# State space output and S5 gate projections in plain fp32 instead of split fp32r

## What was changed

The S5 gate units and the state space output units become `WHOLE`. The S5 activation is written once, in fp32, and used by TensorE as it is. The normalised state space output is scaled into one fp32 tile `hT32`, half of it by ScalarE and half by VectorE. The first load of the experts' query weights shares its place with `hT32` and is issued after the first output projection unit instead of the first state space unit. Semaphore counts (`hi_made`, `hT_ready`) follow from this.

```diff
@@ -77,7 +77,7 @@
 SLOTS = 8
 ROW = 2 * D
 
-WHOLE = [*range(U_UQKVX, U_GAB), *range(U_WO, UNITS)]
+WHOLE = [*range(U_UQKVX, U_GAB), *range(U_GLU, UNITS)]
 SPLIT = UNITS - len(WHOLE)
 
 
@@ -234,8 +234,9 @@
 
         ms_ready, root_ready = sig("ms_ready", 4, 1), sig("root_ready", 4, 1)
         xn_ready = sig("xn_ready", 8, 2)
-        xT_full, hi_made, hT_ready = sig("xT_full", 16, 4), sig("hi_made", 10, 2), sig("hT_ready", 8, 2)
+        xT_full, hi_made, hT_ready = sig("xT_full", 16, 4), sig("hi_made", 6, 2), sig("hT_ready", 4, 2)
         hT32_late = sig("hT32_late", 2)
+        hs_tile0, hs_tile1 = sig("hs_tile0", 2), sig("hs_tile1", 2)
         hx_tile0, hx_tile1 = sig("hx_tile0", 2), sig("hx_tile1", 2)
 
         tile_done = sig("tile_done", 7)
@@ -256,7 +257,7 @@
         phi_ready, frac_ready, trig_ready = sig("phi_ready", 4), sig("frac_ready", 4), sig("trig_ready", 4)
         bu_full, bu_read, state_ready, y_full = sig("bu_full", 4), sig("bu_read", 4), sig("state_ready", 4), sig("y_full", 4)
         tmp_free = sig("tmp_free", 1)
-        ys5_pre, ys5_gelu, ys5_ready = sig("ys5_pre", 4), sig("ys5_gelu", 1), sig("ys5_ready", 1)
+        ys5_pre, ys5_gelu = sig("ys5_pre", 4), sig("ys5_gelu", 1)
 
         conv_ready, silu_ready = sig("conv_ready", 2), sig("silu_ready", 2)
         dt_full, dt_arg, dt_exp, dt_one, dt_log, ad_ready = (sig(n, 1) for n in (
@@ -316,6 +317,7 @@
 
                         sp.wait_ge(xn_ready.sem, xn_ready.at(L, 4))
                         sp.dma_start(gnat, gffn_d[L].partition_broadcast(P)).then_inc(gnat_in.sem, 16)
+                    if n == U_WO:
                         sp.dma_start(wq, wq_d[L * PH].rearrange("p (k c) -> p k c", k=TT)).then_inc(wq_in.sem, 16)
                 with sp.Fori(1, PH) as h:
                     sp.wait_ge(wq_lo.sem, wq_lo.at(L, h))
@@ -388,7 +390,7 @@
                 into_tiles(Cr, pr("cre"), 1.0)
                 into_tiles(Ci, pr("cim"), -1.0).then_inc(frames_ready.sem, 1)
                 pool.drain()
-                weights_lo(U_GAB, U_WO)
+                weights_lo(U_GAB, U_GLU)
                 gathers(L, 0, True)
                 with pool.Fori(1, PH) as h:
                     gathers(L, h, False)
@@ -446,7 +448,7 @@
             hT, bT, wT = (h_hi, h_lo), (b_hi, b_lo), (hT32,)
             ALLP = slice(None)
 
-            xT = (hx32,)
+            xT, sT = (hx32,), (hT32,)
 
             def tile_T(out, w, i, kts, src, k0=0, ready=None):
 
@@ -455,6 +457,9 @@
                         if src is wT:
                             pe.wait_ge(hi_made.sem, at(hi_made, kt // 4 + 1))
                             pe.wait_ge(hT32_late.sem, at(hT32_late, kt // 4 + 1))
+                        elif src is sT:
+                            pe.wait_ge(hs_tile0.sem, at(hs_tile0, kt // 4 + 1))
+                            pe.wait_ge(hs_tile1.sem, at(hs_tile1, kt // 4 + 1))
                         elif src is xT:
                             pe.wait_ge(hx_tile0.sem, at(hx_tile0, kt // 4 + 1))
                             pe.wait_ge(hx_tile1.sem, at(hx_tile1, kt // 4 + 1))
@@ -474,11 +479,11 @@
                     tile_T(out[:, i * SEQ:(i + 1) * SEQ], unit(n + i), 0, KT, src,
                            ready=ready if i == 0 else None).then_inc(unit_used.sem, 1)
 
-            def narrow_T(j, n, k0):
+            def narrow_T(j, n, src):
 
                 out, w = job(j), unit(n)
                 for i in range(2):
-                    m = tile_T(out[:, i * SEQ:(i + 1) * SEQ], w, i, 4, bT, k0)
+                    m = tile_T(out[:, i * SEQ:(i + 1) * SEQ], w, i, 4, src)
                 m.then_inc(unit_used.sem, 1)
 
             def rows_N(bank, n, units, kts, cols, src, before=None):
@@ -542,7 +547,7 @@
                     pe.wait_ge(wq_lo.sem, wq_lo.at(L, h + 1))
                 for kt in range(KT):
                     if first and half == 0 and kt % 4 == 0:
-                        pe.wait_ge(hT_ready.sem, hT_ready.at(L, 6 + kt // 2))
+                        pe.wait_ge(hT_ready.sem, hT_ready.at(L, 2 + kt // 2))
                     q = slice(kt * SEQ + half * P, kt * SEQ + (half + 1) * P)
                     m = product(PJ[0][:, half * SEQ:(half + 1) * SEQ], (wq_h[:, q], wq_l[:, q]),
                                 (h_hi[:, kt, :], h_lo[:, kt, :]), kt == 0, kt == KT - 1)
@@ -754,10 +759,10 @@
                                          xdec[:, g * HALF:(g + 1) * HALF], start=True, stop=True)
                 m.then_inc(s0_full.sem, 1)
                 for i in range(2):
-                    narrow_T(J_ATTN + i, U_ATTN + i, 0)
+                    narrow_T(J_ATTN + i, U_ATTN + i, bT)
                 ssd_decays(1)
                 for i in range(2, 4):
-                    narrow_T(J_ATTN + i, U_ATTN + i, 0)
+                    narrow_T(J_ATTN + i, U_ATTN + i, bT)
                 for n in range(4):
                     columns_T(J_GC + n, U_GC + 2 * n, hT)
                 ssd_diagonal(1)
@@ -767,15 +772,15 @@
                                          start=True, stop=True)
                 m.then_inc(yo_full.sem, 1)
 
-                pe.wait_ge(ys5_ready.sem, ys5_ready.at(L, 1))
+                pe.wait_ge(ys5_gelu.sem, ys5_gelu.at(L, 1))
                 for i in range(4):
-                    narrow_T(J_GLU + i, U_GLU + i, 4)
+                    narrow_T(J_GLU + i, U_GLU + i, (uT,))
                 transposes(lambda k: xn_ready.at(L, 2 + k), xT_full)
                 for i in range(4, 8):
-                    narrow_T(J_GLU + i, U_GLU + i, 4)
+                    narrow_T(J_GLU + i, U_GLU + i, (uT,))
 
                 for i in range(4):
-                    columns_T(J_SSD + i, U_SSD + 2 * i, hT, ready=0 if i == 0 else None)
+                    columns_T(J_SSD + i, U_SSD + 2 * i, sT, ready=0 if i == 0 else None)
                 def merged(v, tt):
                     if tt == 0:
                         pe.wait_ge(merged_ready.sem, merged_ready.at(L, v + 1))
@@ -904,7 +909,7 @@
 
                 def weights_hi(upto):
 
-                    for n in range(max(made[0], U_GAB), min(upto, U_WO)):
+                    for n in range(max(made[0], U_GAB), min(upto, U_GLU)):
                         act.wait_ge(unit_in[n % RING].sem, unit_in[n % RING].at(L, 16 * (n // RING + 1)))
                         if n >= RING:
                             act.wait_ge(unit_used.sem, unit_used.at(L, n - RING + 1))
@@ -981,8 +986,6 @@
                 evac(J_Z + 1, zhalf[:, 1, :])
 
                 act.wait_ge(ys5_pre.sem, ys5_pre.at(L, 4))
-                A(b_hi[:, 4:8, :], uT[:, :, :], ACT.Gelu_apprx_tanh)
-                act.drain()
                 A(uT[:, :, :], uT[:, :, :], ACT.Gelu_apprx_tanh).then_inc(ys5_gelu.sem, 1)
                 act.wait_ge(h_split.sem, h_split.at(L, 1))
                 evac(J_Z + 2, zs[:, 0, HALF:D], ACT.Silu)
@@ -1046,7 +1049,13 @@
                     if i == 0:
                         norm_root(ms_ready.at(L, 2), 1)
                     if i == 1:
-                        norm_hi(lambda k: xT_full.at(L, 4 + k), pr("g_ssd"))
+                        for half in range(2):
+                            act.wait_ge(xT_full.sem, xT_full.at(L, 4 + 2 * half + 1))
+                            for k in range(4):
+                                kt = 4 * half + k
+                                m = A(hT32[:, kt, 0:P], M[half][:, k * P:(k + 1) * P], ACT.Copy,
+                                      scale=pr("g_ssd")[:, kt:kt + 1])
+                            m.then_inc(hs_tile0.sem, 1)
                 weights_hi(U_XQ)
                 act.wait_ge(unit_used.sem, unit_used.at(L, U_WO))
                 peer_hi(0)
@@ -1071,7 +1080,7 @@
                         act.wait_ge(pTx_full.sem, pTx_full.at(L, 2 * tt + kb + 1))
                         A(pTx[:, tt, :, :].rearrange("p h k -> p (h k)")[:, kb * HALF:(kb + 1) * HALF],
                           M[(4, 0)[tt] + kb][:, :], ACT.Copy).then_inc(pTx_ready.sem, 1)
-                assert made[0] == U_WO
+                assert made[0] == U_GLU
 
 
                 def query_out(h):
@@ -1560,9 +1569,6 @@
                                M[4][:, :].rearrange("p (j t) -> p j t", j=4)).then_inc(oT_ready.sem, 1)
 
 
-                dve.wait_ge(ys5_gelu.sem, ys5_gelu.at(L, 1))
-                TTn(b_lo[:, 4:8, :], uT[:, :, :], b_hi[:, 4:8, :].bitcast(F32), ALU.subtract).then_inc(ys5_ready.sem, 1)
-
                 dve.wait_ge(dt_full.sem, dt_full.at(L, 1))
                 dt4 = M[5][:, 0:64].rearrange("p (t a h) -> p t a h", t=TT, a=2)
                 TTn(dts, dt4[:, :, 0, :], bc(pr("dtb"), 1, [P, TT, 16]), ALU.add)
@@ -1661,7 +1667,12 @@
                 norm_rows(zs, root_ready.at(L, 2))
                 s5_branch(1)
                 for half in range(2):
-                    norm_T(lambda k: hi_made.at(L, 2 + k), pr("g_ssd"), (half,))
+                    dve.wait_ge(xT_full.sem, xT_full.at(L, 4 + 2 * half + 2))
+                    for k in range(4):
```

(6 more changed lines are left out.)

## The program it belongs to

```python
for i in range(DEPTH):
    ...
    branch_a = sliding_window_attention(q, k, v, attn_sinks[i]) @ w_attn_out[i]
    ys5 = jax.nn.gelu(s5_mixer(s5_u, ...))                                        # 256 x 512
    branch_b = (ys5 @ s5_glu_a[i]) * jax.nn.sigmoid(ys5 @ s5_glu_b[i])            # 512 x 1024 each
    branch_c = ssd_mixer(ssd_z, ssd_xbc, ssd_dt, ..., ssd_norm[i]) @ w_ssd_out[i] # 1024 x 1024
    g = jax.nn.sigmoid(gates.reshape(b, l, N_BRANCH, D_MODEL))
    merged = g[:, :, 0] * branch_a + g[:, :, 1] * branch_b + g[:, :, 2] * branch_c
    x = x + merged @ w_o[i]
    x = x + memory_cross_attention(...)
    x = x + peer_ffn(...)
```

## Where the time went without the edit

| | before |
|---|---|
| median of 3 runs | 2157.22 us (2155.61 to 2159.67) |
| profiled execution: time, span | 2155.25 us, 2153.3 us |
| TensorE matmul busy, share of span | 1813.9 us, 84% |
| VectorE | 1485.4 us, 69% |
| ScalarE | 946.6 us, 44% |
| GpSimd | 844.6 us, 39% |
| GpSimd making `w_lo` (L374), 88 units | 231.0 us |
| ScalarE making `w_hi` (L911), 88 units | 92.3 us |

### Its profile

How to read it: one execution, slowest core, us unless ns; L and a number is a source line. 1 busy time by engine, 2 the same in 40 slices (tenths; PEclk the granted TensorE clock), 3 DMA queues, 4 the chain that set the end, 5 groups by cost and what they waited for, 6 DMA issues and landing times.

```text
span 2153.3 us, 25857 instructions
## 1 busy us (share of the span) xinstructions
PE 1813.9 (84%) x7346; PEld 1073.1 (50%) x7346; DVE 1485.4 (69%) x3102; ACT 946.6 (44%) x2317; POOL 844.6 (39%) x622
## 2 busy tenths in 40 slices
PE   7999998488788788787989999974888888888876
PEld 6859995244344344242568699843344343343322
DVE  6894363677877877867768835546777777778765
ACT  4447442244444444444445464322454454444443
POOL 1016750144444444444400176502444344344452
PEclk9999999699999999999999999997999999999999
DMA  5344543399999999999933344525999999999997
GB/s 200 117 148 129 155 148 98 159 420 421 421 422 422 422 422 422 422 422 421 391 100 109 128 157 128 168 70 213 420 421 422 422 422 422 422 422 422 422 422 292
DMA packets 103426, 655.92 MB, mean 305 GB/s; under 512 B 11440, under 2 KB 11440, under 8 KB 35504
## 3 DMA queue, kind: packets, MB, share of 16 engines
q0 software_dynamic: 73728, 536.90, 60.0%
q1 hardware_dynamic: 29616, 117.98, 16.3%
HBM read 652.74 MB, written 2.10 MB: 304 GB/s over the span
## 4 chain that ended last, share of the span: by engine, by line
PE 40%; DMA 22%; DVE 21%; ACT 5%; issue 5%; DVEq 4%; POOL 2%; ACTq 1%; POOLq 0%; SPq 0%
DMA arena<-in_table,idx 22%; PE psum L569 15%; PE psum L406 6%; DVE psum L1358 5%; PE psum L407 5%; PE psum L408 5%; PE psum L409 5%; DVE arena L1549 1%; POOL arena L355 1%; PE psum L419 1%; ACT gates L1102 1%; DVE xn L1153 1%; DVE arena L1516 1%; ACTq L1089 1%; ACT small L1099 1%
## 5 line engine op out<-in xcount | busy, mean ns | idle before, releaser
L569 PE MATMUL psum<-arena,gates 128*128 128x512 f32 x2048 | 1003.8, 636 | 263.1 <-ACT gates L1102 262.9
L355 POOL DMA_INDIRECT arena<-in_table,idx x512 | 602.7, 1177 | 900.7 <-PE psum L569 608.7
L1358 DVE CUSTOM_DVE_ANT_0 psum<-arena,xn 128x1024 f32<-128x1024 f32 x512 | 631.4, 1233 | 288.6 <-DMA arena<-in_table,idx 257.2
L569 PEld LDWEIGHTS psum<-arena,gates 128*128 128x128 f32 x2048 | 386.3, 200 | 847.9 <-ACT gates L1102 484.4
L374 POOL TENSOR_TENSOR w_lo<-ring,w_hi 128x1024 fp32r<-128x1024 f32 x88 | 231.0, 2644 | 313.3 <-ACT w_hi L911 312.8
L1097 ACT ACTIVATE small<-small 128x1 f32<-128x1 f32 x512 | 102.7, 201 | 553.7 <-DVE small L1358 553.3
L407 PE MATMUL psum<-h_hi,w_hi 128*128 128x256 f32 x768 | 230.3, 300 | 2.2 <-POOL w_lo L374 1.7
L1102 ACT ACTIVATE gates<-const,small 128x128 f32<-128x128 f32 x512 | 205.6, 402 | 37.1 <-PE psum L569 2.0
L409 PE MATMUL psum<-h_hi,w_lo 128*128 128x256 f32 x768 | 217.3, 283 | 0.0
L408 PE MATMUL psum<-h_lo,w_hi 128*128 128x256 f32 x768 | 217.3, 283 | 0.0
L1099 ACT ACTIVATE small<-small 128x1 f32<-128x1 f32 x512 | 150.7, 294 | 35.4 <-issue 0.4
(11 more groups left out here) (309 smaller groups left out, 2034.1 us busy)
## 6 DMA issues: line engine op xcount, KB each, us to landing
ring<-in_units SPq DMA_DIRECT2D x176, 512.0 KB, 3.5
zs<-in_wq SPq DMA_DIRECT2D x16, 1024.0 KB, 8.9
arena<-in_table,idx POOLq DMA_INDIRECT x512, 12.9
par<-in_par SPq DMA_DIRECT2D x2, 799.0 KB, 6.4
arena<-in_mem SPq DMA_DIRECT2D x1, 1024.0 KB, 6.6
x<-in_x SPq DMA_DIRECT2D x1, 1024.0 KB, 8.6
memT_scratch<-arena SPq DMA_DIRECT2D x1, 1024.0 KB, 4.1
uT<-in_g_ffn SPq DMA_DIRECT2D x2, 512.0 KB, 5.2
```

Of the source, the lines that this page charges most:

```text
L355: pool.indirect_dma_start(out=rows[:, k % SLOTS, :], out_offset=None, in_=table_d, in_offset=bass.IndirectOffsetOnAxis(ap=idx[:, tt, k:k + ...
L569: m = nc.tensor.matmul(M[2 * tt + half][:, :], diag[:, k % 4, :], rows[:, k % SLOTS, D + half * HALF:D + (half + 1) * HALF], start=(first ...
L1358: V.tensor_tensor_reduce(out=junk, in0=rows[:, s, 0:D], in1=xn[:, tt, :], scale=1.0, scalar=0.0, op0=ALU.mult, op1=ALU.add, accum_out=act_ ...
```

## On the chip

About level: a run takes 0.28% more time than it did.

| | before | changed |
|---|---|---|
| median of 20 runs | 2158.9 us (2155.6 to 2161.9) | 2166.5 us (2159.3 to 2172.2) |
| ratio | | 1.0028, 95% interval 1.0019 to 1.0037 |
| span of the profiled execution | 2153.3 us | 2165.0 us |

The ratio is 6.0 us of 2158.9 (4.1 to 8.0). The times of the changed kernel lie in three groups: nine from 2159.3 to 2160.8, eight from 2166.4 to 2167.3, three from 2171.4 to 2172.2. The kernel before shows no such groups. The changed kernel's median falls into the middle group, so the medians are 7.6 us apart, while the means are 5.9 us apart, close to the ratio. The profiled execution belongs to the middle group too, so the two spans must not be subtracted as if they were the result.

The account below looks back on a forecast made before the run. TensorE was taken as the bound from the transposes to the output projection. 6.6 - 1.7 - 1.2 = 3.7 us more per layer, 7.4 in both, less half the old order's losses, about 6 us: 2163 us, range 2156 to 2169.

Parts of the forecast that it names:

- TensorE is the bound there: From the end of the transposes to the output projection, TensorE never pauses; a split product starts every 0.36 us.
- the durations of pipelined matmul records must not be added: In TensorE's dense stretch, the 0.28 us of each record overlap, so summed durations mislead; distances of starts give the price.
- Twelve units of eight products behind the transposes: Four gate units and eight state space units: 12 x 0.55 = 6.6 us more before the output projection starts.
- these losses at 1 to 2 us a layer: Short stretches of lower TensorE clock and one late low part cost the old order this; half was let go.
- The first four S5 gate units hidden in TensorE's wait of 3.2 us: Before the transposes, four dearer gate units' 2.2 us fit into TensorE's 3.21 us wait for the normalised rows.
- the transposes 1.7 us sooner: Per layer, transposes done about 1.7 us sooner, as VectorE's addition no longer runs beside GpSimd's low parts.
- The subtraction for the activation's low part: VectorE's 1.23 us for the activation's low part is on the chain of waits and goes: 1.2 us less per layer.
- The late load of the query weights: Put later, the load still has the rest of the output projection to land in.
- the weight loads that wait for a unit's use: Weight loads now wait for a unit's use, but four ring places leave about 10 us.
- a term of 2.4 us: The activation's low part off the chain of waits, 1.2 us less a layer, expected as 2.4 us in both layers.

Follow-up runs that it names:

- second trace: The changed kernel run again unedited, beside the kernel before: median 2163.4 us against 2158.1, ratio 1.0029; span of this trace 2158.2 us.

## Afterwards

### Why the prediction was right, and the step of it that fell

The main cause of the 6.0 us by which the changed kernel is slower is the price of a product on TensorE, in a stretch where nothing but TensorE counts. A plain fp32 product of 128 x 256 takes 0.432 us, three fp32r matmuls for the same product 0.36 us. With 16 products more a layer on the same data the stretch grew by 6.9 us with plain products and by 5.5 us with split ones. In this stretch, from the end of the state space's own matmuls to the start of the output projection, the change adds 3.8 us in the first layer (53.2 to 57.0) and 3.4 in the second (53.6 to 57.0), 7.2 together, and these numbers are the same in two traces whose spans differ by 6.8 us.

Point by point:

- That TensorE is the bound there, and that the durations of pipelined matmul records must not be added, held. By the mean durations on the page of the profile, 300 + 283 + 283 ns against two records of 383 ns, a plain product looks cheaper; by the starts it is dearer. The Trainium skill, "FP8 and Floating Point Precision", section "TensorE Precision Notes", counts four passes through the array for true fp32. Against the three products of the split form that would be, as an estimate from that page, 4 to 3; the trace has 0.432 to 0.36, 1.2 to 1, so the direction agrees and the size does not.
- Twelve units of eight products behind the transposes at 0.55 us more each, 6.6 us a layer: measured, 5.9 and 6.1 us. (The prediction's own prices, 8 x 0.43 against 8 x 0.36 us, give 0.56 to 0.58 us a unit; 0.57 was measured.) Twelve units now take 41.3 us (282.60 to 323.88), where they took 35.4 us. At full clock the old ones would have taken 34.6 us (12 x 8 x 0.36), so the term is 6.7 us, less 0.8 and 0.6 us that the old order lost there to the half clock and to a late low part. The prediction had put these losses at 1 to 2 us a layer and let half of them go; all of them went.
- The first four S5 gate units hidden in TensorE's wait of 3.2 us before the transposes, and the transposes 1.7 us sooner: they fit, and the transposes ended 2.1 and 2.7 us sooner, counted from the last state space matmul. The addition on VectorE fell from 2.72 to 0.69 us, the scalings behind it, which the prediction did not count, from 3.09 to 1.42 us, and the clock no longer fell in the transposes. With the state space output alone made plain, the 3.2 us wait stayed, and the stretch was 8.6 us longer in the two layers instead of 7.2.
- The subtraction for the activation's low part, 1.2 us a layer off the chain of waits: this is the step that fell. In the changed kernel the small VectorE operations behind it ended 1.0 us sooner, but the stretch began at 266.85 us, where it had begun at 266.86. With the subtraction moved off the chain and nothing else changed, the kernel took 2159.2 us against 2158.1, ratio 1.0009 (1.0000 to 1.0018), where 2.4 us less was expected. The two traces show where it went in this execution. TensorE's timeline around the first gate units, before:

```profile
159.22 2.58 PE L688 MATMUL psum<-const,gates 128*128 128x128 f32 x16
...
171.58 0.39 PE L407 MATMUL psum<-h_hi,w_hi 128*128 128x256 f32 x1 [1.15 <-POOL w_lo L374]
```

and in the changed kernel, the same 16 transposes:

```profile
159.28 3.68 PE L693 MATMUL psum<-const,gates 128*128 128x128 f32 x16
```

  The 1.15 us wait for a low part, the one that the subtraction had caused, is gone. But the transposes ten microseconds earlier took 1.1 us more, at a granted clock of 0.50 (157 to 162 us) instead of 0.66. In the second trace of the changed kernel the stretch began 0.9 us sooner. The term was also read from one layer of one trace: in the second layer the same wait of TensorE was 0.57 us, and in the two other traces of kernels that keep the subtraction in its place (the state space output alone plain, and the kernel before with 16 split products more) it was 0.4 us in one layer and nothing in the other. So there was less than 2.4 us to gain, and the median of the times shows nothing of it. That the clock takes the rest back is argued from these two traces and not shown.
- The late load of the query weights, and the weight loads that wait for a unit's use: no wait of TensorE in the stretch, as forecast. With the S5 gates alone made plain, and this load at its old place, it did delay a unit, and TensorE waited 1.26 us for its low part.

What is left beside the 7.2 us varies from one execution to the next. Outside the stretch the first trace of the changed kernel is 4.5 us longer than that of before (2165.0 - 2153.3 - 7.2), the second 2.3 us shorter (2158.2 - 2153.3 - 7.2). It goes with the granted clock in the short stages, which is argued and not shown. It also weighs as much as the main cause: nine of the twenty executions took 2159.3 to 2160.8 us, hardly more than the 2158.9 us of the kernel before, and the second trace, of an execution of 2160.3 us, still has the 7.2 us in its stretches. On average some 1.2 us of the 7.2 are given back outside them (7.2 - 6.0), and no run says by what.

So the prediction's total was in part luck. Its 6 us met the measured 6.0 with a term of 2.4 us that was not there, with 7.2 us in the stretches where its terms give 2 x (6.6 - 1.7) less the 1 to 2 us let go, 7.8 to 8.8, and with the 1.2 us outside that it did not have. Its 2163 us stood on a kernel before of 2157.2 us, which has 2158.9 in twenty runs; the changed kernel's median is 2166.5.

### What to carry to other kernels

Read the price of a matmul from the distance of starts in a dense stretch, not from the mean duration of its group: here the group means speak for the change and the starts against it. Taking work from engines that do not set the end (82 us from GpSimd, 39 from ScalarE) pays only where it shortens a wait of the engine that does; here that was one wait of 3.2 us a layer, and it did pay for four of the sixteen dearer units. A wait on the chain of one trace is a promise for that execution: the wait counted here was 1.15 us in one layer, 0.57 in the next and nothing in other traces. Before counting one, look for it in the other layer, and at whether the engine behind it runs at its full clock there.

### What the runs showed of the hardware

- fp32r matmuls of 128 x 256, each with its own weight load, start every 0.12 us at full clock; a plain fp32 one takes 0.432 us and leaves two records. Three fp32r matmuls are thus cheaper on TensorE than the one plain product that they stand for; what they cost besides is on ScalarE and GpSimd.
- A VectorE addition of 128 x 512 with both inputs in SBUF took 2.72 us beside a GpSimd subtraction and 0.69 us without one; two scalings of 128 x 1024 took 3.09 and 1.42 us.
- The mean granted clock over nearly the same instructions of the same kernel was 0.77 in one execution and 0.89 in another (cross-attention, 369 to 384 us). The changed kernel's times lie in three groups about 6 us apart. The Trainium skill, "TensorE: Matmul & The Clock Gate", section "What's actually happening", says that the clock gate's window runs freely and does not start anew with a kernel. By that rule the same short stages meet it differently in each execution, and the two traces agree (stages ahead of and behind the stretch differ by 0.9 to 2.7 us, the dense stretch by nothing).
